# Layer 1's keys of the memory tokens projected in layer 0's expert stage, and keys kept head dimension first

## The edit

Layer 1's units `mk0` and `mk1` leave the list of dense weights, and its four key jobs and both layers' transposes leave the fill. The key weights of layer 1 come as eight chunks of 128 features (1024 x 128, 0.52 MB). In layer 0's expert stage each gang projects one chunk against the memory tokens (loaded once more, 1.05 MB, into the idle `XT`) into bank 3, ScalarE copies the result to `STAGE`, and GpSimd stores it (128 x 256, 0.13 MB) to the output and then loads the next chunk. Layer 1 later loads its keys (1.05 MB) from the output into `KTP`. Layer 0's keys are now computed in that layout directly, by matmuls of 256 columns. The output `mem_k` is laid out head dimension first, and the host turns it. `KTP` and the last home of the cached keys change places, and the convolution's first load counts on the semaphore of the small loads.

```diff
-DENSE = [... (*_COLS[l], "mk0", "mk1", "mv0", "mv1", ...)]
+DENSE = [... (*_COLS[l], *(("mk0", "mk1") if l == 0 else ()), "mv0", "mv1", ...)]
-        MK = MEMB[:, 0, KC * MEM:].rearrange("p (i d) -> p i d", i=MT_)
+        KTP = MEMB[:, 0, KC * MEM:].rearrange("p (k m) -> p k m", k=KC)
-        KTP = shared.rearrange("p (k m) -> p k m", k=KC)
-        KV = [*[r.take(2 * D) for _ in range(FRESH)], MEMB[:, 0, 0:2 * D], MEMB[:, 0, 2 * D:]]
+        KV = [*[r.take(2 * D) for _ in range(FRESH)], MEMB[:, 0, 0:2 * D], MEMB[:, 1, 2 * D:]]
+        CHUNK = r.take(KC, P)
+        later_mem = XT[:].rearrange("p k t -> p (k t)")[:, 0:KC * MEM]
+        STAGE = gz[:, 0:MEM]
...
-            plan(("fill", l), *[("memtok", f"mk{j}", i) for j in range(2) for i in range(MT_)])
+            if l == 0:
+                plan(("fill", l), *[("memkey", f"mk{j}", i) for j in range(2) for i in range(2)])
-            plan(("fill", l), *[("kt", "kt", j) for j in range(4)])
         BETWEEN = [
             {(0, 1): 2, (0, 2): 1, (0, 3): 2, (0, 4): 1, (1, 1): 2, (1, 2): 1, (1, 3): 2, (1, 4): 1,
-             (2, 1): 1, (2, 2): 1, (2, 3): 1, (2, 4): 1, (3, 1): 2, (3, 2): 1, (3, 3): 1, (3, 4): 4, (4, 0): 1},
-            {(0, 1): 1, (0, 2): 1, (0, 3): 1, (0, 4): 1, (1, 1): 1, (1, 3): 1,
-             (2, 1): 1, (2, 3): 1, (3, 1): 1, (3, 3): 1, (3, 4): 4, (4, 0): 1},
+             (2, 1): 1, (2, 2): 1, (2, 3): 1, (2, 4): 1, (3, 1): 2, (3, 2): 1, (3, 3): 1, (4, 0): 1},
+            {(0, 1): 1, (0, 3): 1, (1, 1): 1, (1, 3): 1, (2, 1): 1, (3, 1): 1, (4, 0): 1},
         ]
...  # SyncE
                 sp.dma_start(MEMB[:, 0, 0:KC * MEM], I["mem_t"]).then_inc(S("mem_in"), 16)
                 if l:
+                    sp.wait_ge(S("memk_out"), 16 * (GANGS + 1))
+                    sp.dma_start(KTP.rearrange("p k m -> p (k m)"), O["mem_k"][l]).then_inc(S("mem_in"), 16)
...  # GpSimd, ahead of layer 0's expert stage
+                if l == 0:
+                    pool.dma_start(CHUNK.rearrange("p k n -> p (k n)"), I["later_keys"][0]).then_inc(S("chunk_in"), 16)
+                    pool.wait_ge(S("logits"), TT)
+                    pool.dma_start(later_mem, I["mem_t"]).then_inc(S("chunk_in"), 16)
+                    for g in range(GANGS):
+                        pool.wait_ge(S("key_sb"), g + 1)
+                        pool.dma_start(O["mem_k"][1][:, g * MEM:(g + 1) * MEM], STAGE).then_inc(S("memk_out"), 16)
+                        pool.wait_ge(S("memk_out"), 16 * (g + 2))
+                        if g + 1 < GANGS:
+                            pool.dma_start(CHUNK.rearrange("p k n -> p (k n)"), I["later_keys"][g + 1]).then_inc(S("chunk_in"), 16)
...  # TensorE, the job that replaces memtok for layer 0's keys
+                        for f in range(2):
+                            for k in range(KC):
+                                last = mm(bank[:, f * MEM:(f + 1) * MEM], w[:, k, (2 * c + f) * P:(2 * c + f + 1) * P], memT[:, k, :],
+                                          start=(k == 0), stop=(k == KC - 1))
...  # TensorE, in each gang
                             last.then_inc(S(f"pwt_ps{l}"), 1)
+                            if l == 0:
+                                pe.wait_ge(S("chunk_in"), pp * 32 + (16 * odd + 32))
+                                for k in range(KC):
+                                    last = mm(ps[:, 3, 0:MEM], CHUNK[:, k, :], later_memT[:, k, :], start=(k == 0), stop=(k == KC - 1))
+                                last.then_inc(S("key_ps"), 1)
                             pe.wait_ge(S(f"ht{l}"), it + 2)
                             for u in range(4):
                                 unit(odd * UNITS + 8 + u, turn, HT, [4, 5])
+                            if l == 0:
+                                pe.wait_ge(S("key_sb"), it + 1)
...  # ScalarE, in each gang; and after the last one
+                        if l == 0:
+                            act.wait_ge(S("key_ps"), it + 1)
+                            fn(STAGE, ps[:, 3, 0:MEM], ACT.Copy).then_inc(S("key_sb"), 1)
+                    if l == 0:
+                        act.wait_ge(S("memk_out"), 16 * (GANGS + 1))
```

More of the change, by code:

```diff
@@ L38 @@
           ("carry", 288), ("valid", 3), ("eps", 2), ("rev", 8)]
-DENSE = [(l, name) for l in range(2) for name in (*_COLS[l], "mk0", "mk1", "mv0", "mv1", "out0", "out1", "mq0", "mq1", "mo0", "mo1")]
+DENSE = [(l, name) for l in range(2) for name in (*_COLS[l], *(("mk0", "mk1") if l == 0 else ()), "mv0", "mv1", "out0", "out1", "mq0", "mq1", "mo0", "mo1")]
 class Steps:
@@ L234, in build @@
         EXTRA = r.take(2, KC * HALF)
+        CHUNK = r.take(KC, P)
+        later_mem = XT[:].rearrange("p k t -> p (k t)")[:, 0:KC * MEM]
+        later_memT = later_mem.rearrange("p (k m) -> p k m", k=KC)
+        STAGE = gz[:, 0:MEM]
         F = HEADS * DK
@@ L244, in build @@
                 units.append((l, name))
-            for name in ("mk", "mv"):
+            for name in (("mk", "mv"), ("mv",))[l]:
                 for j in range(2):
@@ L425, in _ @@
                 if l:
+                    sp.wait_ge(S("memk_out"), 16 * (GANGS + 1))
+                    sp.dma_start(KTP.rearrange("p k m -> p (k m)"), O["mem_k"][l]).then_inc(S("mem_in"), 16)
+                if l:
                     sp.wait_ge(S("ln_done"), 9 * l)
@@ L463, in _ @@
                         sp.wait_ge(S("pipe_full"), number(("fill", l)))
-                        sp.wait_ge(S("memk_out"), 16 * (l + 1))
                     if i >= HOMES:
@@ L473, in _ @@
                     elif not ring_units[:r].count(None):
-                        sp.wait_ge(S("memk_out"), 16 * (l + 1))
+                        if l == 0:
+                            sp.wait_ge(S("memk_out"), 16)
                         sp.wait_ge(S("memv_out"), 16 * (l + 1))
@@ L502, in _ @@
             st = Steps(pool, S("pool_step"))
-            pool.dma_start(conv_in, I["conv_rows"]).then_inc(S("conv_in"), 16)
+            pool.dma_start(conv_in, I["conv_rows"]).then_inc(S("small_in"), 16)
             def load(dst, src, sem):
@@ L556, in _ @@
                     pool.dma_start(O["conv_s"][0].rearrange("b j w -> (b j) w"), conv_tok[2:2 + 2 * DB, :]).then_inc(S("stores"), 16)
-                pool.wait_ge(S("pipe_free"), number(("fill", l), "mk1"))
-                pool.dma_start(O["mem_k"][l, 0].rearrange("(i p) h d -> p i (h d)", p=P), MK).then_inc(S("memk_out"), 16)
+                if l == 0:
+                    pool.wait_ge(S("pipe_free"), number(("fill", l), "mk1"))
+                    pool.dma_start(O["mem_k"][l], KTP.rearrange("p k m -> p (k m)")).then_inc(S("memk_out"), 16)
                 pool.wait_ge(S("rms"), count_at("rms", l, HEADS))
@@ L577, in _ @@
                     st.tell(pool.tensor_scalar(ACC[0:ROWS[t], t, :], X[0:ROWS[t], t, :], ALPHA, None, ALU.mult), S("acc_base"))
-            pool.wait_ge(S("memk_out"), 16 * DEPTH)
+                if l == 0:
[8 more added lines that the diff above has]
+                            pool.dma_start(CHUNK.rearrange("p k n -> p (k n)"), I["later_keys"][g + 1]).then_inc(S("chunk_in"), 16)
+            pool.wait_ge(S("memk_out"), 16 * (GANGS + 1))
             pool.wait_ge(S("memv_out"), 16 * DEPTH)
@@ L620, in run_jobs @@
                     elif kind == "gz":
-                        pe.wait_ge(S("small_in"), 16 * 6)
+                        pe.wait_ge(S("small_in"), 16 * 7)
                         for k in range(KC):
@@ L642, in run_jobs @@
                             unit_landed(pe, l, name)
+                        if name == "mv0" and c == 0:
+                            pe.wait_ge(S("mem_in"), 16 * (1 + 2 * l))
+                        w = wslot(l, name)
+                        for k in range(KC):
+                            last = mm(bank, memT[:, k, c * P:(c + 1) * P], w[:, k, :], start=(k == 0), stop=(k == KC - 1))
+                    elif kind == "memkey":
+                        if c == 0:
+                            unit_landed(pe, l, name)
                         if name == "mk0" and c == 0:
@@ L645, in run_jobs @@
                         w = wslot(l, name)
-                        for k in range(KC):
-                            last = mm(bank, memT[:, k, c * P:(c + 1) * P], w[:, k, :], start=(k == 0), stop=(k == KC - 1))
+                        for f in range(2):
+                            for k in range(KC):
+                                last = mm(bank[:, f * MEM:(f + 1) * MEM], w[:, k, (2 * c + f) * P:(2 * c + f + 1) * P], memT[:, k, :],
+                                          start=(k == 0), stop=(k == KC - 1))
                     elif kind == "ct":
@@ L651, in run_jobs @@
                             last = tr(bank[0:2 + 2 * DB, k * P:(k + 1) * P], conv_tail[:, k, :], ident)
[L652 to L657, removed]
                     last.then_inc(S("pipe_full"), 1)
@@ L1059, in empty_jobs @@
                         at = HALF * int(name[2])
-                        dst = MK if name[:2] == "mk" else VP
```

(20 more changed lines are left out.)

## The computation

```python
# mem_prompt (1, 256, 1024); w_mk, w_mv (2, 1024, 1024)
mk_p = jnp.einsum('bmd,ldk->lbmk', mem_prompt, w_mk).reshape(DEPTH, bsz, mlen, MEM_HEADS, MEM_HD)
mv_p = jnp.einsum('bmd,ldk->lbmk', mem_prompt, w_mv).reshape(DEPTH, bsz, mlen, MEM_HEADS, MEM_HD)

def memory_attention(x, mem_k, mem_v, w_mq, w_mo):
    q = (x @ w_mq).reshape(bsz, T, MEM_HEADS, MEM_HD)
    s = jnp.einsum('bthd,bmhd->bhtm', q, mem_k) * (MEM_HD ** -0.5)
    p = jax.nn.softmax(s, axis=-1)
    o = jnp.einsum('bhtm,bmhd->bthd', p, mem_v).reshape(bsz, T, MEM_HEADS * MEM_HD)
    return o @ w_mo
# per layer: x = LN(a*x + recurrence(x)); x = LN(a*x + memory_attention(x)); x = LN(a*x + experts(x))
```

## Baseline

| what | before |
|---|---|
| median of 3 runs | 1682.68 us (1679.38 to 1684.86) |
| the profiled execution, its time / its span | 1684.79 us / 1683.0 us |
| TensorE matmul busy, of the span | 1440.5 us (86%), 8800 instructions |
| TensorE weight load busy | 728.8 us (43%) |
| VectorE, ScalarE, GpSimd busy | 362.4, 232.5, 106.5 us |
| moved by DMA, mean | 536.82 MB, 319 GB/s |
| the software queue q0 | 1600 packets, 4.71 MB |
| chain that ended last: TensorE, DMA | 54%, 42% (of it 41% `W` from the experts' weights) |

### Profiler output for the unedited kernel

How to read it: one execution, slowest core, us unless ns; L and a number is a source line. 1 busy time by engine, 2 the same in 40 slices (tenths; PEclk the granted TensorE clock), 3 DMA queues, 4 the chain that set the end, 5 groups by cost and what they waited for, 6 DMA issues and landing times.

```text
span 1683.0 us, 20924 instructions
## 1 busy us (share of the span) xinstructions
PE 1440.5 (86%) x8800; PEld 728.8 (43%) x8800; DVE 362.4 (22%) x874; ACT 232.5 (14%) x456; POOL 106.5 (6%) x189
## 2 busy tenths in 40 slices
PE   8999999999776877687899999999997667866877
PEld 6675547553322332132366555476533213321332
DVE  1145430151101110110301453401511011101104
ACT  2321211211000000000113221012110001000001
POOL 2122100010000000000003220000100000000000
PEclk9999999999977897988999999999999889888869
DMA  9333646859999999999933344468689999999995
GB/s 359 151 128 127 198 165 285 365 209 406 427 429 428 427 429 428 428 428 428 380 118 120 124 147 166 170 252 357 266 354 426 428 428 427 429 428 428 429 428 213
DMA packets 60092, 536.82 MB, mean 319 GB/s; under 512 B 5534, under 2 KB 22974, under 8 KB 26880
## 3 DMA queue, kind: packets, MB, share of 16 engines
q1 hardware_dynamic: 56704, 524.97, 75.6%
q10 hardware_dynamic: 1728, 6.29, 1.1%
q0 software_dynamic: 1600, 4.71, 0.8%
HBM read 523.46 MB, written 12.49 MB: 318 GB/s over the span
## 4 chain that ended last, share of the span: by engine, by line
PE 54%; DMA 42%; DVE 2%; ACT 2%; issue 1%; SPq 0%; DVEq 0%; ACTq 0%
DMA W<-in_experts 41%; PE ps L619 13%; PE ps L928 7%; PE ps L647 7%; PE ps L668 7%; PE ps L908 4%; PE ps L634 2%; PE ps L768 1%; PE ps L593 1%; PE ps L701 1%; PE ps L798 1%; PE ps L684 1%; PE ps L826 1%; PE ps L790 1%; PE ps L607 1%
## 5 line engine op out<-in xcount | busy, mean ns | idle before, releaser
L928 PE MATMUL ps<-W,scr 128*32 128x512 f32 x1536 | 235.0, 752 | 96.3 <-DMA W<-in_experts 94.3
L619 PE MATMUL ps<-XT,W 128*128 128x288 f32 x896 | 224.8, 413 | 10.7 <-DMA W<-in_first 7.9
L619 PEld LDWEIGHTS ps<-XT,W 128*128 128x128 f32 x896 | 172.1, 193 | 59.8 <-issue 8.5
L908 PE MATMUL ps<-scr,X 128*128 128x128 f32 (+1 forms) x864 | 173.2, 334 | 0.0
L1548 DVE TENSOR_TENSOR scr<-scr,ps 128x512 f32<-128x512 f32 x16 | 11.0, 688 | 720.9 <-PE ps L928 720.9
L928 PEld LDWEIGHTS ps<-W,scr 128*32 128x32 f32 x1536 | 50.1, 127 | 255.1 <-DMA W<-in_experts 148.7
L908 PEld LDWEIGHTS ps<-scr,X 128*128 128x128 f32 (+1 forms) x864 | 133.7, 210 | 59.3 <-issue 29.0
L928 PE MATMUL ps<-scr 128*32 128x512 f32 x768 | 106.4, 684 | 53.8 <-DMA scr<-in_experts 53.6
L928 PE MATMUL ps<-MEMB,scr 128*32 128x512 f32 x768 | 99.0, 654 | 26.3 <-DMA MEMB<-in_experts 26.3
L647 PE MATMUL ps<-W,MEMB 128*128 128x512 f32 x256 | 113.4, 596 | 0.5 <-ACT XT L1032 0.5
L928 PEld LDWEIGHTS ps<-scr 128*32 128x32 f32 x768 | 23.8, 119 | 130.1 <-DMA scr<-in_experts 82.0
(11 more groups left out here) (261 smaller groups left out, 1201.0 us busy)
## 6 DMA issues: line engine op xcount, KB each, us to landing
W<-in_experts SPq DMA_DIRECT2D x96, 2048.0 KB, 35.3
scr<-in_experts SPq DMA_DIRECT2D x48, 2048.0 KB, 35.8
MEMB<-in_experts SPq DMA_DIRECT2D x48, 2048.0 KB, 32.9
W<-in_dense SPq DMA_DIRECT2D x32, 2048.0 KB, 9.3
scr<-in_memory SPq DMA_DIRECT2D x24, 1024.0 KB, 10.8
MEMB<-in_memory SPq DMA_DIRECT2D x8, 1024.0 KB, 21.3
out_gla_s<-scr SPq DMA_DIRECT2D x8, 512.0 KB, 3.1
GB<-in_ln_g ACTq DMA_DIRECT2D x6, 512.0 KB, 3.9
```

Source lines behind the costliest of these rows:

```text
L619: last = mm(bank[:, 0:NT], w[:, k, a:a + P], XT[:, k, :], start=(k == 0), stop=(k == KC - 1))
L908: last = mm(ps[:, k // 4, (k % 4) * P:(k % 4 + 1) * P], pairs_of_x(t)[:, k // 2, :, k % 2], PG[0:ROWS[t], t, :, :].rearrange("p j c -> p ( ...
L928: last = mm(ps[j * CAP:(j + 1) * CAP, bank, :], x[:, k, j * CAP:(j + 1) * CAP], w[:, j, i, c * HALF:(c + 1) * HALF], start=(part % 4 == 0 ...
```

## On the chip

The edit hardly moved the run time (-0.31%).

| what | before | after |
|---|---|---|
| median of 20 runs each | 1684.26 us (1677.89 to 1686.96) | 1678.63 us (1670.96 to 1685.56) |
| ratio of the times | | 0.9969, 95% interval 0.9957 to 0.9981 |
| the profiled execution, its time / its span | 1684.79 us / 1683.0 us | 1677.49 us / 1675.7 us |
| TensorE matmul busy | 1440.5 us, 8800 instructions | 1423.7 us, 8896 instructions |
| TensorE weight load busy | 728.8 us | 742.7 us |

The account below looks back on a forecast made before the run. Transfers were taken to bound layer 0's expert stage, TensorE layer 1's recurrence. 1682.7 - 27 (layer 1) - 1.5 (layer 0) + 13.5 (expert stage) = 1667.7 us; predicted 1668 us, 8 times in 10 between 1660 and 1679.

Parts of the forecast that it names:

- layer 1 gives 27 us: Layer 1's recurrence: removing four key jobs (28.4 us) and transposes (about 2.7 us), less 4 us for waits, saves 27 us.
- the 31 us of removed work: Layer 1's recurrence: four key jobs of 7.1 us each, 28.4 us, plus about 2.7 us of transposes and their wait.
- the 1 us behind head 2's state matmuls: Layer 1's recurrence: without the job that hid ScalarE's work up to 1002.2 us, TensorE waits about 1 us.
- the exchange of states in head 1: Layer 1's recurrence: only a short job stays ahead of head 1's scores, uncovering part of the exchange; within the 4 us deducted.
- +13.5 us for 6.3 MB at 428 GB/s: Layer 0's expert stage: added chunks, memory tokens and stores cost 14.7 us, taken as 13.5 us; projections fit TensorE's idle time.
- The prediction's case for a slower kernel: Whole kernel: a third of 31 us comes back, small transfers cost 20 us in the saturated queue; 1691 us, slower with 0.08.
- 1.5 us forecast: Layer 0: losing transposes saves 2.7 us, key jobs of 7.4 instead of 7.1 us cost 1.2 us; gain 1.5 us.

## Looking back

### Why the direction was right and the size wrong

**The step that failed: "layer 1 gives 27 us".** The prediction took 4 us off the 31 us of removed work, for waits that the jobs had covered; 21 us would have been right. Measured, layer 1's recurrence became 9.8 us shorter (127.5 to 117.7 us in the profiles). This is the main cause of the small gain, 5.6 us by the medians where 15 us were forecast. The removed jobs had done two things beside their own work. They had covered waits: the short job of 2 us that was left ahead of head 1's scores uncovered 4.2 us of waiting for the state's transfer, and gaps of 1.0 and 1.1 us opened in heads 1, 2 and 3, 7.4 us in all (for the gap of 1.0 us the profile names nothing that TensorE waited for). And they had kept TensorE mostly at its upper clock: after the change the granted clock over the recurrence was 0.85 in place of 0.97, and the same matmuls took 13 us longer.

**That the waits and the clock are the cause was shown by putting the jobs back and by curing both.** With four jobs of the same length put back the kernel took 1691.79 us, 13 us above the changed kernel and not 28; there was no wait for the states, and the granted clock over the recurrence was 0.96. With a long job ahead of head 1 and two matmuls of no use (1.98 us) placed in the gap of each of heads 1 to 3, the recurrence took 102.3 us at a granted clock of 0.98, 25.2 us less than before, and the kernel 1664.75 us (ratio to before 0.9892, 0.9878 to 0.9907). So in this profile the work removed was worth close to the forecast's 27 us. With the long job alone the kernel took 1677.23 us: the wait was gone, but the clock fell in head 0. With the two matmuls in heads 2 and 3 alone it took 1675.32 us, which its interval (0.9934 to 0.9984) does not tell from the changed kernel.

**How much of it the added matmuls did is less sure.** What they do to the clock shows in the state update of heads 2 and 3 with the matmuls around it: 14.4 and 16.1 us in the two profiles with them, 20.0 to 23.1 us in four profiles with neither them nor a job in the gap, 16.1 and 17.7 us in two with a job there. But of the 12.1 us by which they seem to shorten the recurrence when added to the long job, 6.6 us lie in head 0, ahead of the first of them, in code that both kernels share. The medians differ by 12.5 us all the same; what shortened head 0 stays open.

**What the prediction had looked at was right and too narrow.** It named the 1 us behind head 2's state matmuls (1.11 us measured) and the exchange of states in head 1. It priced only the idle time, and gave the exchange less than its 4.2 us. It priced all matmuls at the full clock, although the trace of the kernel before already had slow ones in this stretch: two matmuls of no use that stand between the halves of the state update took 3.61 us in head 2 and 1.98 us in head 3. The Trainium skill says of the clock in "TensorE: Matmul & The Clock Gate", Part 1, that "the default state is throttled, and activity releases the throttle". The traces agree in part: behind the wait of 4.16 us the granted clock stood at 0.50, and with the order changed and six matmuls added it stood at 0.98 over the recurrence in place of 0.85; but in head 3 it stood at 0.50 to 0.51 from 1036 to 1044 us although TensorE was busy all that time.

**The expert stage: right in mechanism and nearly in size.** The forecast was +13.5 us for 6.3 MB at 428 GB/s; measured were 11.3 us against the kernel before. With all key work left out of the stage it took 439.4 us in place of 452.4 us, 13.0 us less; with the bytes kept and seven eighths of the projection left out it took 453.8 us. The bytes are paid, the matmuls are not. The prediction's case for a slower kernel was that only a third of the 31 us comes back and that the small transfers disturb the saturated queue for 20 us. Its first half came true, 9.8 of 31 us. The second did not: the rate stayed at 427 GB/s and a chunk landed 10.4 us after its issue (median), where the experts' units take 32 to 36 us. The Trainium skill says in "DMA: Bandwidth & Descriptors", section "Queues, rings and completion order", that each DMA engine takes turns between the queues it has work for; the chunks' landing in 10.4 us agrees.

**Layer 0: 1.5 us forecast, 4.5 us measured.** The transposes left nearly as forecast, 2.4 us. The key jobs with 256 columns became hardly dearer (7.07 us where 7.4 us were expected and 7.03 us stood before), and two matmuls of no use behind the last head, which both kernels have, ran in 1.98 us in place of 3.55 us, which is again the clock (1.00 granted there in place of 0.52). The last 0.7 us lie ahead of the first changed job. In the profiles of the six runs the first expert unit starts at 370.4 to 372.7 us, so the gain is 2.5 to 4.8 us. Layer 1's projections and its expert stage moved by 1.7 and 2.6 us between the two profiles with the same work; a sum of such terms can't be trusted below that.

**The time fell inside the range by luck.** 1678.63 us lies just inside the stated 1660 to 1679 us, though the largest term was 17 us off: layer 0 gave 3 us more than forecast, the bytes cost 2 us less, and stretches that the change leaves alone were 4.3 us shorter in the profile.

### What to carry to other kernels

Work that fills gaps on a busy engine need not be worth its duration: before it is moved, list for each place what it covers, and ask whether the clock holds when it is gone. Where the clock falls, a few matmuls that nobody needs, put into the gap itself, are worth a try before the move is judged: two of them in each of two gaps of 1.11 us shortened those heads by 2.6 and 4.8 us in the profiles. Check such a gain in the times too: with these four alone the median fell by only 3.3 us, inside the noise, and with six and the order of the jobs changed by 13.9 us. Work moved into a stage bound by transfers may be free in engine time and still pay for every byte: here 6.3 MB cost 11 to 13 us, more than the 9.8 us that the clock and the waits had left of the gain on the other side.

### What the runs showed of the hardware

TensorE's granted clock fell to its lower level with the engine nearly always busy: in the last head the gap ahead was only 1.11 us, yet matmuls that take 7.2 us at the full clock took 12.6 us. With the order of the jobs changed the same happened in head 0 behind 9 us of jobs without a gap. The same code doesn't meet it in the same place each time: the two matmuls between the halves of head 0's state update took 3.39 us in the profile of the changed kernel and 1.98 us in that of the kernel with matmuls added in heads 2 and 3 alone. The times of kernels whose gaps are not all filled scattered more: 20 runs of the changed kernel cover 14.6 us and 12 runs of the one with matmuls added in heads 2 and 3 cover 21.3 us, where 20 runs of before cover 9.1 us; that the clock is the reason is likely and not shown. What exactly in the mix of short matmuls lets the clock fall stays open; no run here separates the gap from the small matmuls ahead of it.
